# Twelve attention heads moved in between pieces of the projections and of the output projection

**Profile.** One profiled execution on the slowest core, in us unless ns is written; L12 is line 12 of the kernel. 1 busy time (PEld: TensorE's weight loads), 2 busy tenths in 40 slices (PEclk: granted clock), 3 DMA queues, 4 the chain that ended last, 5 costly groups with the idle time before them and its releaser, 6 DMA issues.

```text
span 874.3 us, 11806 instructions
## 1 busy us (share of the span) xinstructions
PE 779.7 (89%) x4786; PEld 595.2 (68%) x4786; DVE 429.1 (49%) x718; ACT 340.4 (39%) x511; POOL 100.8 (12%) x118
## 2 busy tenths in 40 slices
PE   3999998989997768758999899779998999898997
PEld 2887677765554324428999788668876887686875
DVE  4665354542211011056887555766649545465462
ACT  4663254210000000045557555425437445646331
POOL 0224010000000000010000366520000404000000
PEclk9999589999999889888999999869999999797999
DMA  9967405959999999990455322106553555111201
GB/s 340 354 233 277 185 1 208 424 228 422 421 404 420 421 421 421 406 372 22 177 193 198 140 97 97 49 0 211 187 192 121 176 187 190 49 48 49 91 6 48
DMA packets 60917, 185.47 MB, mean 212 GB/s; under 512 B 4672, under 2 KB 6976, under 8 KB 49600
## 3 DMA queue, kind: packets, MB, share of 16 engines
q1 hardware_dynamic: 60160, 183.36, 55.7%
q10 hardware_dynamic: 704, 1.36, 0.5%
HBM read 183.66 MB, written 1.05 MB: 211 GB/s over the span
## 4 chain that ended last, share of the span: by engine, by line
PE 68%; DMA 10%; DVE 9%; ACT 6%; POOL 3%; issue 2%; SPq 1%; ACTq 0%; DVEq 0%; POOLq 0%
PE bank L1577 10%; PE bank L1579 10%; PE bank L1578 10%; PE bank L1741 4%; DMA x_residual<-in_w_down 3%; DMA ring<-in_w_gate 3%; DMA arena<-in_w_down 3%; PE bank L1836 3%; PE bank L1715 3%; PE bank L1837 3%; PE bank L1838 3%; PE bank L1783 2%; DVE ring_r L1051 2%; PE bank L1643 2%; PE bank L1752 2%; PE bank L2004 2%
## 5 line engine op out<-in xcount | busy, mean ns | idle before, releaser
L1051 DVE TENSOR_TENSOR ring_r<-ring,ring_r 128x2048 fp32r<-128x2048 f32 x72 | 165.8, 2322 | 46.7 <-ACT ring_r L624 46.5
L1577 PE MATMUL bank<-ring_r 128*128 128x512 f32 x352 | 141.6, 402 | 19.7 <-DVE ring_r L1051 14.9
L624 ACT ACTIVATE ring_r<-ring 128x2048 fp32r<-128x2048 f32 x72 | 136.8, 1914 | 36.6 <-PE bank L1579 32.9
L1579 PE MATMUL bank<-ring_r,hT_r 128*128 128x512 f32 x352 | 138.3, 393 | 0.0
L1578 PE MATMUL bank<-ring_r 128*128 128x512 f32 x352 | 138.2, 393 | 0.0
L1577 PEld LDWEIGHTS bank<-ring_r 128*128 128x128 f32 x352 | 66.9, 190 | 34.4 <-DVE ring_r L1051 14.9
L1579 PEld LDWEIGHTS bank<-ring_r,hT_r 128*128 128x128 f32 x352 | 66.8, 190 | 14.5
L1578 PEld LDWEIGHTS bank<-ring_r 128*128 128x128 f32 x352 | 66.9, 190 | 13.6 <-issue 0.5
L1741 PE MATMUL bank<-ring,arena 128*32 128x256 f32 x640 | 65.7, 395 | 9.5 <-DMA ring<-in_w_gate 9.5
L1305 DVE TENSOR_TENSOR wr<-bank,wr 128x256 f32<-128x256 f32 x8 | 3.4, 425 | 132.5 <-ACT wr L746 132.5
L1741 PE MATMUL bank<-arena 128*32 128x256 f32 x384 | 54.0, 430 | 7.8 <-DMA arena<-in_w_gate 7.8
(11 more groups left out here) (280 smaller groups left out, 1392.5 us busy)
## 6 DMA issues: line engine op xcount, KB each, us to landing
ring<-in_w_up SPq DMA_DIRECT2D x28, 1024.0 KB, 24.0
arena<-in_w_gate SPq DMA_DIRECT2D x20, 1024.0 KB, 21.5
ring<-in_m_in SPq DMA_DIRECT2D x20, 1024.0 KB, 7.6
arena<-in_w_down SPq DMA_DIRECT2D x16, 1024.0 KB, 23.0
ring<-in_w_in SPq DMA_DIRECT2D x12, 1024.0 KB, 11.4
ring<-in_w_gate SPq DMA_DIRECT2D x12, 1024.0 KB, 15.4
ring<-in_m_out SPq DMA_DIRECT2D x8, 1024.0 KB, 5.2
ring<-in_ple_gate SPq DMA_DIRECT2D x8, 1024.0 KB, 5.1
```

Of the source, the lines that this page charges most:

```text
L624: act.activation(w_hi(h, of), ring[:, of.slot(of.split[h]), :], ACT.Copy).then_inc(w_hi_ready, 1)
L1051: dve.tensor_tensor(ring_r[:, slot, :], ring[:, slot, :], w_hi(h, of).bitcast(F32), ALU.subtract)\
L1577: pe.matmul(banks[bank0 + t][:, :], a, wh[:, k, :], start=kt == 0, stop=False)
L1579: ins = pe.matmul(banks[bank0 + t][:, :], b, wh[:, k, :], start=False, stop=kt == n_kt - 1)
```

**Timings so far.**

| what | us |
|---|---|
| median of 3 runs | 876.62 (872.69 to 877.87) |
| the profiled execution, its own time | 876.04 |
| its span | 874.3 |
| TensorE busy | 779.7 (89%) |
| VectorE busy | 429.1 (49%) |
| ScalarE busy | 340.4 (39%) |
| GpSimd busy | 100.8 (12%) |

**Task.**

```python
def first_block(x, ...):
    h = rms_norm(x, norm1_g)
    proj = h @ w_in                                   # 1024 -> 3072
    q_d, k_d, v_d, q_m, k_m, v_m = jnp.split(proj, splits, axis=-1)   # 512 columns each
    y_d = diff_attention(q_d, k_d, v_d, ...)          # 4 heads, two maps of 64 columns each
    y_m = moba_attention(q_m, k_m, v_m, ...)          # 8 heads of 64 columns
    x = x + jnp.concatenate([y_d, y_m], axis=-1) @ w_out
    return x + hier_moe(rms_norm(x, norm2_g), router_group, router_expert, w_gate, w_up, w_down)

# diff_attention, one head: logits of both maps + bias, softmax, then
    w = p[:, :, 0] - lam * p[:, :, 1]
    out = rms_norm(w @ v, sub_g) * (1.0 - lambda_init)
# moba_attention with 256 tokens is one block: causal softmax(q k / 8 + bias) @ v
```

**Modification.** The first three chunks (q, k, v of the first kind) stay as they were. From there TensorE's order is written out by hand: chunks 3, 4 and 5 are cut into 24 pieces of six matmuls, and logits, turned weights and values of heads 0 to 6 stand between the pieces; heads 6 to 11 stand between pieces of the output projection's first units (one piece of six matmuls a head). The output projection's units are ordered by input half, not by output chunk, so that units 12 and 13 need only the first kind's heads; units 14 and 15 follow the heads. Logits have two banks (6, 7) and not four, turned weights and head outputs one bank each (4 and 5) and not two. The bias is rounded and split on GpSimd and no longer on ScalarE and VectorE. ScalarE's and VectorE's orders are written out to match.

```diff
-        units_a += [wide(w_out, c, h) for c in range(2) for h in range(2)]
+        units_a += [wide(w_out, c, h) for h in range(2) for c in range(2)]
...
-        LOGIT_BANKS = [0, 1, 2, 7]
+        LOGIT_BANKS = [6, 7]
+        PROB_BANK, PV_BANK = 4, 5
...
 ScalarE, after the first three chunks
             exps(0)
-            for u in range(UNITS + 1):
+            hi(10, of=WeightsA)
+            exps(1)
+            squares_moba(3, 2)
+            copy_probs(0)
+            squares_diff(0)
+            hi(11, of=WeightsA)
+            exps(2)
+            copy_turned(2, qT_a[:, 4:8, :], gq[:, 1:2])
+            copy_probs(1)
+            squares_diff(1)
+            hi(12, of=WeightsA)
...
 GpSimd
-            project(0, hss, hrs, hss_ready, hrs_ready)
-            for u in range(DIFF_HEADS):
+            project(0, hss, hrs, hss_ready, hrs_ready, (0,))
+            pool.wait_ge(bias_loaded, 16)
+            pool.tensor_copy(flip_r, C("flip"))
+            pool.tensor_copy(hank_hi, hank).then_inc(hank_hi_ready, 1)
+            pool.wait_ge(hank_hi_ready, 1)
+            pool.tensor_tensor(hank_lo, hank, hank_hi.bitcast(F32), ALU.subtract).then_inc(hank_lo_ready, 1)
+            project(0, hss, hrs, hss_ready, hrs_ready, (1, 2))
...
 VectorE
             maxima(0)
-            for u in range(UNITS + 2):
+            lo(9, of=WeightsA)
+            combine(0)
+            maxima(1)
+            heads_moba(3, 2)
+            lo(10, of=WeightsA)
+            combine(1)
+            outputs(0)
+            maxima(2)
+            lo(11, of=WeightsA)
...
+            for u in range(6, UNITS):
+                if u == 6:
+                    outputs(4)
                 if u + 1 < UNITS:
                     maxima(u + 1)
-                if u < UNITS:
-                    combine(u)
-                if u >= 2:
-                    outputs(u - 2)
-            turn(1, ga, split=True, bank0=3)
-            lo(14, of=WeightsA)
+                combine(u)
+                outputs(u - 1)
+                if u == 10:
+                    lo(14, of=WeightsA)
+            outputs(UNITS - 1)
+            turn(1, ga, split=True, bank0=4, halves=(1,))
+            lo(15, of=WeightsA)
...
 TensorE
+            def chunk(c, first, last):
+
+                for j in range(first, last):
+                    i = j // 4
+                    part_a(2 * c + i, 4 * i, 2 * (c % 2), 6 * (j % 4), 6 * (j % 4) + 6)
...
+            chunk(3, 0, 4)
+            pe.wait_ge(hank_lo_ready, 1)
+            logits(0, 0)
+            chunk(3, 4, 5)
+            logits(0, 1)
+            chunk(3, 5, 6)
+            logits(1, 2)
+            chunk(3, 6, 7)
+            logits(1, 3)
+            chunk(3, 7, 8)
+            turn_probs(0)
+            pe.wait_ge(proj_act, 6)
+            chunk(4, 0, 1)
+            values(0)
+            chunk(4, 1, 2)
+            logits(2, 4)
...
+            turn_probs(4)
+            chunk(5, 5, 6)
+            logits(6)
+            pe.wait_ge(qkT_ready, 8)
+            turn(1, lambda n: (y_ready, DIFF_HEADS), bank0=0, halves=(0,))
+            turn_probs(5)
+            chunk(5, 6, 8)
+            for u in range(6, UNITS):
+                if u == 6:
+                    pe.wait_ge(proj_act, 12)
+                    values(4)
+                if u + 1 < UNITS:
+                    logits(u + 1)
+                turn_probs(u)
+                values(u - 1)
+                if u == 6:
+                    pe.wait_ge(lo_turned, 6)
+                j = u - 6
+                part_a(12 + j // 4, 0, 2 * (j // 4), 6 * (j % 4), 6 * (j % 4) + 6)
+            values(UNITS - 1)
+            turn(1, lambda n: (y_ready, UNITS), bank0=4, halves=(1,))
+            part_a(13, 0, 2, 12, 24)
+            product(hT_hi, hT_lo, 0, 14, 1, ready=(lo_turned, 6), n_kt=KT, kt0=4, of=WeightsA)
+            product(hT_hi, hT_lo, 2, 15, 1, n_kt=KT, kt0=4, of=WeightsA,
+                    middle=lambda: turn(2, lambda n: (x_ready, n + 1), src=x, halves=(0,)))
```

More of the change, by code:

```diff
@@ L223, in two_blocks @@
         hss, hrs = A(TT, 8), A(TT, 8)
+        sqd = A(TT, P)
         lamv = A(4, 64)
@@ L489, in two_blocks @@
         SPLIT_TURNS = [0, 1, 3, 4, 5, 6, 7]
-        LOGIT_BANKS = [0, 1, 2, 7]
+        LOGIT_BANKS = [6, 7]
+        PROB_BANK, PV_BANK = 4, 5
+        TURN_BANK = [4, 4, 2, 0]
         SPLIT_AT = [1, 4, 8, 12]
@@ L655, in copy_turned @@
                         act.wait_ge(t_ps, 2 * jj + t + 1)
-                        src, to = cols(banks[4 + t][:, :], 4), dst[:, :, P * t:P * t + P]
+                        src, to = cols(banks[(TURN_BANK[jj] if of is WeightsA else 4) + t][:, :], 4), dst[:, :, P * t:P * t + P]
                         if gain is None:
@@ L662, in project @@
                 for c, kind in enumerate(kinds):
-                    late = of is WeightsA and c == 5
-                    if not late:
-                        hi(h0 + 2 * c + 4, of=of)
+                    hi(h0 + 2 * c + 4, of=of)
                     act.wait_ge(used, at + 2 * c + 2)
@@ L680, in project @@
                         pend = None
[L681 to L686, removed]
+                    hi(h0 + 2 * c + 5, of=of)
                     if kind == "qk":
@@ L691, in project @@
                     copy_turned(*pend)
+                return copy_turned
             act.wait_ge(gains_ready, 1)
-            project(["qk", "qk", "v", "qk", "qk", "v"], used_a, 0, proj_act, proj_dve, qkT_ps, qkT_ready,
-                    sq_a, v_a, [(qT_a[:, 0:4, :], gq[:, 0:1]), (kT_a[:, 0:4, :], None),
-                                      (qT_a[:, 4:8, :], gq[:, 1:2]), (kT_a[:, 4:8, :], None)], 0, of=WeightsA)
+            copy_turned = project(["qk", "qk", "v"], used_a, 0, proj_act, proj_dve, qkT_ps, qkT_ready,
+                    sq_a, v_a, [(qT_a[:, 0:4, :], gq[:, 0:1]), (kT_a[:, 0:4, :], None)], 0, of=WeightsA)
             def exps(u):
@@ L703, in exps @@
                         act.wait_ge(wT_ps, unit_of(m - 4) + 1)
-                    bank = banks[LOGIT_BANKS[m % 4]]
+                    bank = banks[LOGIT_BANKS[m % 2]]
                     act.activation(probs[:, m % 4, 0:128], bank[:, 0:128], ACT.Exp, bias=nmax[:, m, 0:1],
@@ L708, in exps, with copy_probs, squares_diff @@
                                    accum_out=psum_[:, m, 1:2]).then_inc(probs_ready, 1)
-            exps(0)
-            for u in range(UNITS + 1):
+            def copy_probs(u):
+                act.wait_ge(wT_ps, u + 1)
+                if u >= 2:
+                    act.wait_ge(pv_ps, u - 1)
+                act.activation(wT[:, u % 2, :], banks[PROB_BANK][:, 0:384], ACT.Copy).then_inc(wT_ready, 1)
+            def squares_diff(u):
+                act.wait_ge(pv_ps, u + 1)
+                for t in range(TT):
+                    ins = act.activation(sqd[:, t, :], banks[PV_BANK][:, 128 * t:128 * t + 128],
+                                         ACT.Square, accum_out=ssd[:, u, t:t + 1])
+                ins.then_inc(sqd_ready, 1)
@@ new lines, in squares_moba, with evict_values @@
+            def squares_moba(c, j):
+                act.wait_ge(used_a, 2 * c + 2)
+                act.wait_ge(proj_dve, 2 * j)
+                for t in range(TT):
+                    act.activation(sq_a[:, t, :], banks[2 * (c % 2) + t][:, :], ACT.Square, scale=rs[:, 0, t:t + 1])                       .then_inc(proj_act, 1)
+            def evict_values():
+                act.wait_ge(used_a, 12)
+                for t in range(TT):
+                    act.activation(v_a[:, t, 512:1024], banks[2 + t][:, :], ACT.Identity, scale=rs[:, 0, t:t + 1])                       .then_inc(proj_act, 1)
@@ new lines, in _ @@
+            exps(0)
+            hi(10, of=WeightsA)
[9 more added lines that the diff above has]
+            hi(12, of=WeightsA)
+            exps(3)
+            squares_moba(4, 3)
+            copy_probs(2)
+            squares_diff(2)
+            hi(13, of=WeightsA)
@@ L712, in _ @@
+            copy_turned(3, kT_a[:, 4:8, :], None)
+            copy_probs(3)
+            exps(4)
+            squares_diff(3)
+            exps(5)
+            copy_probs(4)
+            exps(6)
+            turned_hi(1, (0,))
+            copy_probs(5)
+            evict_values()
+            for u in range(6, UNITS):
                 if u + 1 < UNITS:
                     exps(u + 1)
-                if u < UNITS:
-                    act.wait_ge(wT_ps, u + 1)
-                    if u >= 2:
-                        act.wait_ge(pv_ps, u - 1)
-                    act.activation(wT[:, u % 2, :], banks[3 + u % 2][:, 0:384], ACT.Copy).then_inc(wT_ready, 1)
@@ L719, in _ @@
[L719 to L728, removed]
+                copy_probs(u)
+                if u == 9:
+                    hi(14, of=WeightsA)
@@ L729, in _ @@
+            turned_hi(1, (1,))
+            hi(15, of=WeightsA)
             squares(1)
@@ L975, in norm, with project @@
                 pool.wait_ge(rs_ready, i + 1)
```

(146 more changed lines are left out.)

**Estimate beforehand.** TensorE was taken to set the pace where the change acts, the loads to bound the experts' stage. 12 us clock plus 7 us covered waits, against 5 us new waits, gave about 14 us; with loss 10 us: 866.6 us, range 857 to 877.

**Outcome.** The kernel now needs 2.1% more time.

The kernel became slower: 895.12 us (890.84 to 898.88, 4 runs) against 876.12 us, a ratio of 1.0207 with a 95% interval of 1.0173 to 1.0241. The profiled execution took 898.88 us, the longest of the four, and its span is 897.1 us, 22.8 us above that of before. Every ratio leaves out executions more than 1.5% above the fastest of the same kernel: four of the kernel before (896.3 to 897.3 us) and three of the last experiment.

What follows compares the result with a forecast made beforehand.

Steps and rivals of the forecast that it cites:

- Dense products as neighbours keep the clock high, 12 us less.: First kind's heads on TensorE: 28 us at clock 0.58 become 16 us at full speed between dense products.
- New waits: 5 us.: Two logit banks, single banks for turned weights and outputs, and VectorE's fixed order cost TensorE 5 us.
- Pieces cover waits of some 7 us.: TensorE's waits before, between and after the heads (about 2 at 86, 3 from 114, 2.5 at 141 us) get covered.
- The last output comes 5 us earlier, and the loads set the end.: Experts' loads wait for the last head's output, only about 5 us earlier, and bound their stage: at most 14 us gained.
- The way to the other side: Heads wait for the three-engine chain, 1.5 us each, clock low, loads later: about 884 us; chance of over 1% slower 0.12.

Runs made afterwards that it cites:

- the last experiment: Changed kernel with bias split back on ScalarE and VectorE, sums issued early and roots taken up late, six output-projection pieces behind the last head: 886.94 us, ratio 1.0103.

**Why the prediction was wrong.**

The prediction was 866.6 us, 10 us faster; at 895.1 us the kernel came 19 us slower. Main cause: the hand-written orders and the bias split on GpSimd made TensorE wait more, and its granted clock fell behind the waits. In the profiled executions TensorE reached the experts 22.0 us later (192.76 and not 170.79 us). 12.7 us of it are more idle time (17.7 against 5.0 us from 40 us on), and 9.3 us are the same matmuls taking longer, at a mean clock of 0.85 against 0.91.

**"Dense products as neighbours keep the clock high, 12 us less."** This step failed most. The time that the clock took was to fall by 12 us and rose from 11.8 to 22.9 us (the share of full speed that wasn't granted, times the stretch from 40 us to the experts). The clock was lost behind waits, and with products between the heads the low stretches lay on the products too. Shown twice: with the same matmuls in an order with fewer waits the clock rose to 0.96 and the kernel took 879.2 us; with useless matmuls in five waits it was 1.00 and the time 882.9 us.

**"New waits: 5 us."** Mis-sized: the five largest groups of waits ahead of the experts alone are 16.2 us (6.8, 3.0, 2.6, 2.4 and 1.4). VectorE's order put the second kind's sums, two waits for GpSimd's roots and a weight split ahead of what the next heads needed. Sending the sums first, doing a head's combination while GpSimd works, and turning k two pieces later gave back about 15 us, waits and clock together.

**The bias split** had no term in the sum. On GpSimd it held two VectorE subtractions up from 4.5 to 13.3 us, and TensorE idled 6.8 us. With the split put back alone the kernel took 889.5 us, some 7 us less; moved alone into the kernel before it cost about 9 us (887.9 us), the low clock behind the wait included.

**"Pieces cover waits of some 7 us."** There were not 7 us to cover. Of the three waits named, the one ahead of the heads was 1.5 us and the one behind them 2.4 us, but from 114 to 119 us, where 3 us were counted, TensorE was busy for 4.95 of the 5 us. The 1.5 and 2.4 us are gone after the change; the new waits outweigh them. And in the second kind's heads there was nothing to cover at full clock. A head took 4.21 us with a piece beside it and 2.79 us without one, and the piece alone takes 1.39 us: the two add up. There TensorE's own work is the limit.

**"The last output comes 5 us earlier, and the loads set the end."** The output came 33 us later (173.6 against 140.6 us), and yet the way from arrival to the experts' end hardly changed: 212.0 to 213.2 us in the profiles of all eight kernels (before, after and six variants), whether the output came 19 or 30 us ahead of arrival. With the output projection's six pieces moved behind the last head the output came 7 us earlier and the end no earlier (900.2 us). So the limit that the prediction took off its gain, a bound by the loads, did not set the end in any of these kernels. Whether it would if arrival came much earlier than 170 us was not tried.

**The way to the other side** was named rightly in kind: heads waiting for a chain through three engines, clock low in the gaps, 884 us. It was given too small a chance (0.12) and too small a size. The fewer banks, which the prediction gave as a reason for its new waits, are not the main one: the other order kept the banks and came within some 3 us of the kernel before (879.2 us). What the banks cost by themselves stays open. With the split put back, the other order and the pieces behind the last head together, the kernel took 886.9 us in the median; only its best execution, 875.0 us, is level with before.

**What to carry to other kernels.**

Before heads are put between products, write each engine's order down with the round trips in it: an engine that hands a value to another and stands for the answer holds up all that is behind it, so send, do other work, and collect late. Count the waits that remain twice, for their length and for the clock that may fall behind them, and look whether the work to be interleaved has waits to fill at all. A job moved to GpSimd because that engine is idle is not free for VectorE: compare the length of VectorE's own instructions beside it (here 13.3 and not 4.5 us).

**What the runs showed that was not expected.**

- A wait alone doesn't fix when the clock falls. Before the change TensorE idled 2.4 us at 141 us and the clock stayed at 1.00 behind it, while it fell behind a wait of 1.5 us at 87 us. The wait of 2.4 us at 93 us was followed by 0.52 in the profile after the change, and by 1.00 (96 to 102 us) in two variants: the one with the bias split put back and the one with the output projection's six pieces moved behind the last head, whose TensorE work is the same up to there. Why it falls in one and not in the other stays open. The changed kernel's four executions, 890.8 to 898.9 us with mean clocks of 0.934 to 0.925, follow the same scale.
- The same heads can run throughout at either level: the second kind's took 2.79 us each at 2.4 GHz in the kernel before, and 5.02 us each at 1.2 GHz with the pieces moved behind the last head, where TensorE counted as busy for 29.0 of 30 us. After the change, with six product matmuls between two heads, the clock came back at about 158 us; with heads alone it did not in that variant. But in the kernel before it came back at 114 us with nothing but heads, so products are not needed for it.
- Useless matmuls in the waits, 128 of them, made the kernel about 13 us faster.
